# First tokens and key weights in 4 KB rows, four places for normalised keys, a ring of 21 weight slots, and the engines' orders to match

## The diff under test

The tokens come as four transfers of two tiles (4 KB a partition) instead of eight, and the key weights of the first three pairs as one item each instead of two halves. The order of the first products follows them, and 38 warming matmuls stand ahead instead of 24. Normalised keys have 4 buffers instead of 8; the ring has 21 slots instead of 19, and 3 instead of 5 slots open where the keys stood. The lists of stages of all three engines are reordered, so the items are also loaded in another order; the squares of QN (`qsq`), which stood before the first four query items on ScalarE, stand after three of them. In the diff two plans are cut to the parts spoken of.

```diff
 FIRST_PAIRS = 3
-FIRST = [(0, 0), (0, 1), (1, 0), (1, 1), (0, 2), (1, 2), (2, 0), (2, 1), (2, 2), (0, 3), (1, 3), (2, 3)]
-FIRST += [(a, k) for k in range(4, KT) for a in range(FIRST_PAIRS)]
+FIRST = [(a, k) for a in range(2) for k in range(4)] + [(a, k) for a in range(2) for k in (4, 5)]
+FIRST += [(2, k) for k in range(6)] + [(a, k) for k in (6, 7) for a in range(FIRST_PAIRS)]
...
 PE_PLAN = [
-    ("first",), ("q", 0, 0), ("stats",), ("q", 0, 1), ("q", 0, 2), ("q", 0, 3), ("sums", 0), ("v", 0, 0), ("sums", 1),
-    ("v", 0, 1), ("k", 3), ("v", 0, 2), ("q", 1, 0), ("sums", 2), ("v", 0, 3), ("turn", 0), ("sums", 3), ("q", 1, 1),
-    ("q", 1, 2), ("k", 4), ("v", 1, 0), ("scores", 0), ("q", 1, 3), ("sums", 4), ("k", 5), ("turn", 1), ("scores", 1),
-    ("v", 1, 1), ("tails", 0), ("v", 1, 2), ("v", 1, 3), ("sums", 5), ("scores", 2), ("k", 6), ("tails", 1), ("k", 7),
-    ("mix", 0), ("sums", 6), ("scores", 3), ("tails", 2), ("scores", 4), ("sums", 7), ("mix", 1), ("tails", 3), ("mix", 2),
-    ("scores", 5), ("wo", 0, 0), ("tails", 4), ("mix", 3), ("scores", 6), ("tails", 5), ("mix", 4), ("scores", 7),
-    ("tails", 6), ("mix", 5), ("wo", 0, 1), ("wo", 0, 2), ("mix", 6), ("tails", 7), ("mix", 7), ("wo", 0, 3), ("wo", 1, 0),
+    ("first",), ("q", 0, 0), ("q", 0, 1), ("q", 0, 2), ("stats",), ("v", 0, 0), ("q", 0, 3), ("sums", 0), ("v", 0, 1),
+    ("v", 0, 2), ("sums", 1), ("q", 1, 0), ("v", 0, 3), ("sums", 2), ("k", 3), ("q", 1, 1), ("q", 1, 2), ("sums", 3),
+    ("turn", 0), ("k", 4), ("v", 1, 0), ("k", 5), ("sums", 4), ("scores", 0), ("q", 1, 3), ("v", 1, 1), ("sums", 5),
+    ("tails", 0), ("scores", 1), ("v", 1, 2), ("scores", 2), ("k", 6), ("tails", 1), ("turn", 1), ("v", 1, 3), ("sums", 6),
+    ("scores", 3), ("mix", 0), ("k", 7), ("tails", 2), ("mix", 1), ("scores", 4), ("tails", 3), ("mix", 2), ("sums", 7),
+    ("scores", 5), ("tails", 4), ("mix", 3), ("scores", 6), ("tails", 5), ("mix", 4), ("scores", 7), ("wo", 0, 0),
+    ("tails", 6), ("mix", 5), ("wo", 0, 1), ("tails", 7), ("mix", 6), ("wo", 0, 2), ("mix", 7), ("wo", 0, 3), ("wo", 1, 0),
     ("wo", 1, 1), ("wo", 1, 2), ("wo", 1, 3),
 ]
...
 ACT_PLAN = [
-    ("const",), ("th", 0), ("sq", 0), ("fhi", 0, 0), ("th", 1), ("sq", 1), ("fhi", 1, 0), ("th", 2), ("sq", 2),
-    ("fhi", 2, 0), ("th", 3), ("sq", 3), ("fhi", 0, 1), ("th", 4), ("sq", 4), ("fhi", 1, 1), ("th", 5), ("sq", 5),
-    ("fhi", 2, 1), ("th", 6), ("sq", 6), ("th", 7), ("sq", 7), ("xoh",), ("qsq",), ("hi", "q", 0, 0), ("hi", "q", 0, 1),
...
+    ("const",), ("th", 0), ("th", 1), ("sq", 0), ("fhi", 0, 0), ("fhi", 0, 1), ("th", 2), ("th", 3), ("fhi", 1, 0),
+    ("fhi", 1, 1), ("sq", 1), ("th", 4), ("th", 5), ("fhi", 2, 0), ("fhi", 2, 1), ("th", 6), ("th", 7), ("sq", 2),
+    ("sq", 3), ("sq", 4), ("xoh",), ("hi", "q", 0, 0), ("sq", 5), ("hi", "q", 0, 1), ("sq", 6), ("hi", "q", 0, 2), ("qsq",),
...
 DVE_PLAN = [
...
-    ("lo", "wo", 1, 1), ("mixl", 0), ("ksql", 7), ("ms", 6), ("soft", 3), ("kn", 6), ("ms", 7), ("mixl", 1), ("soft", 4),
-    ("kn", 7), ("mixl", 2), ("soft", 5), ("mixl", 3), ("lo", "wo", 1, 2), ("soft", 6), ("mixl", 4), ("soft", 7),
-    ("mixl", 5), ("lo", "wo", 1, 3), ("mixl", 6), ("mixl", 7),
+    ("lo", "wo", 0, 1), ("kn", 6), ("mixl", 0), ("lo", "wo", 0, 2), ("lo", "wo", 0, 3), ("soft", 3), ("ksql", 7),
+    ("mixl", 1), ("lo", "wo", 1, 0), ("soft", 4), ("ms", 7), ("mixl", 2), ("soft", 5), ("kn", 7), ("mixl", 3),
+    ("lo", "wo", 1, 1), ("soft", 6), ("mixl", 4), ("soft", 7), ("mixl", 5), ("lo", "wo", 1, 2), ("lo", "wo", 1, 3),
...
+FIRST_HI = {(a, h): n + 1 for n, (_, a, h) in enumerate(s for s in ACT_PLAN if s[0] == "fhi")}
+FIRST_LO = {(a, h): n + 1 for n, (_, a, h) in enumerate(s for s in DVE_PLAN if s[0] == "flo")}
...
-A_SLOTS, K_SLOTS, Z_SLOTS = 3, 8, 2
-
-RAW_SLOTS, HI_SLOTS = 19, 6
+A_SLOTS, K_SLOTS, Z_SLOTS = 3, 4, 2
+
+RAW_SLOTS, HI_SLOTS = 21, 6
 
 ROOMS = {
     "TOKEN": (8, max(USED["k", PAIRS - 1], USED["v", 3, 1])),
-    "KEY": (5, DONE_BEFORE["scores", PAIRS - 1]),
+    "KEY": (3, DONE_BEFORE["scores", PAIRS - 1]),
     "VALUE0": (2, DONE_BEFORE["mix", PAIRS // 2 - 1]),
...
-            def load_tokens(k):
-                sp.dma_start(XT[:, k, :], xt_in[:, k, :]).then_inc(xt_loaded[k], 16)
-
-            def load_first(a, h):
-                sp.dma_start(raw(("k", a))[:, half(h)], w_in[a][:, half(h)]).then_inc(first_loaded[FIRST_PAIRS * h + a], 16)
+            def load_tokens(n):
+
+                sp.dma_start(XT[:, 2 * n:2 * n + 2, :], xt_in[:, 2 * n:2 * n + 2, :]).then_inc(xt_loaded[n], 16)
+
+            def load_first(a):
+                sp.dma_start(raw(("k", a)), w_in[a]).then_inc(first_loaded[a], 16)
 
             sp.dma_start(VEC[:], vec_in).then_inc(vec_loaded, 16)
-            load_tokens(0)
-            load_first(0, 0)
-            for n in range(1, FIRST_PAIRS):
-                load_tokens(n)
-                load_first(n, 0)
-            for n in range(FIRST_PAIRS):
-                load_tokens(FIRST_PAIRS + n)
-                load_first(n, 1)
-            for k in range(2 * FIRST_PAIRS, KT):
-                load_tokens(k)
+            for a in range(FIRST_PAIRS):
+                load_tokens(a)
+                load_first(a)
+            load_tokens(FIRST_PAIRS)
             sp.dma_start(XOT[:], xq_t_in).then_inc(xq_t_loaded, 16)
             for name in ITEMS[FIRST_PAIRS:]:
                 load(name)
-                if name == ("q", 0, 1):
+                if name == ITEMS[FIRST_PAIRS + 1]:
                     sp.dma_start(QN[:], xq_in).then_inc(xq_loaded, 16)
...
-                keep_warm(24, bank(0))
+                keep_warm(38, bank(0))
                 for a, k in FIRST:
                     pe.wait_ge(hl_done, k + 1)
-                    pe.wait_ge(first_lo, FIRST_PAIRS * (k // 4) + a + 1)
+                    pe.wait_ge(first_lo, FIRST_LO[a, k // 4])
```

More of the change, by code:

```diff
@@ L62 @@
 ACT_PLAN = [
[11 rows of a table removed]
-    ("log", 3), ("prob", 2), ("rk", 6), ("log", 4), ("mixh", 1), ("rk", 7), ("prob", 3), ("mixh", 2), ("log", 5),
-    ("hi", "wo", 1, 2), ("prob", 4), ("mixh", 3), ("log", 6), ("prob", 5), ("mixh", 4), ("log", 7), ("prob", 6),
-    ("mixh", 5), ("hi", "wo", 1, 3), ("mixh", 6), ("prob", 7), ("mixh", 7),
[11 rows of a table added]
+    ("mixh", 1), ("hi", "wo", 1, 1), ("log", 4), ("prob", 3), ("mixh", 2), ("log", 5), ("rk", 7), ("prob", 4), ("mixh", 3),
+    ("log", 6), ("prob", 5), ("mixh", 4), ("log", 7), ("hi", "wo", 1, 2), ("prob", 6), ("mixh", 5), ("hi", "wo", 1, 3),
+    ("prob", 7), ("mixh", 6), ("mixh", 7),
 ]
 DVE_PLAN = [
-    ("tl", 0), ("flo", 0, 0), ("tl", 1), ("add", 1), ("flo", 1, 0), ("tl", 2), ("add", 2), ("flo", 2, 0), ("tl", 3),
-    ("add", 3), ("flo", 0, 1), ("tl", 4), ("add", 4), ("flo", 1, 1), ("tl", 5), ("add", 5), ("flo", 2, 1), ("tl", 6),
[9 rows of a table removed]
-    ("kn", 7), ("mixl", 2), ("soft", 5), ("mixl", 3), ("lo", "wo", 1, 2), ("soft", 6), ("mixl", 4), ("soft", 7),
-    ("mixl", 5), ("lo", "wo", 1, 3), ("mixl", 6), ("mixl", 7),
-]
+    ("tl", 0), ("tl", 1), ("flo", 0, 0), ("flo", 0, 1), ("tl", 2), ("tl", 3), ("flo", 1, 0), ("flo", 1, 1), ("add", 1),
+    ("tl", 4), ("tl", 5), ("flo", 2, 0), ("flo", 2, 1), ("tl", 6), ("tl", 7), ("xos",), ("add", 2), ("xol",), ("add", 3),
[8 rows of a table added]
+    ("mixl", 1), ("lo", "wo", 1, 0), ("soft", 4), ("ms", 7), ("mixl", 2), ("soft", 5), ("kn", 7), ("mixl", 3),
+    ("lo", "wo", 1, 1), ("soft", 6), ("mixl", 4), ("soft", 7), ("mixl", 5), ("lo", "wo", 1, 2), ("lo", "wo", 1, 3),
+    ("mixl", 6), ("mixl", 7),
+]
+FIRST_HI = {(a, h): n + 1 for n, (_, a, h) in enumerate(s for s in ACT_PLAN if s[0] == "fhi")}
+FIRST_LO = {(a, h): n + 1 for n, (_, a, h) in enumerate(s for s in DVE_PLAN if s[0] == "flo")}
 GU_ORDER = [(u, i) for h in range(2) for u in range(3) for i in (2 * h, 2 * h + 1)]
@@ L360, in build @@
         scale_loaded, xown_loaded, xq_loaded, xq_t_loaded = sem("scale_loaded"), sem("xown_loaded"), sem("xq_loaded"), sem("xq_t_loaded")
-        xt_loaded = [sem(f"xt_loaded{i}") for i in range(KT)]
-        first_loaded = [sem(f"first_loaded{i}") for i in range(2 * FIRST_PAIRS)]
+        xt_loaded = [sem(f"xt_loaded{n}") for n in range(KT // 2)]
+        first_loaded = [sem(f"first_loaded{a}") for a in range(FIRST_PAIRS)]
         raw_full = [sem(f"raw_full{s}") for s in range(RAW_SLOTS + sum(count for count, _ in ROOMS.values()))]
@@ L521, in first_hi_half @@
             def first_hi_half(a, h):
-                act.wait_ge(first_loaded[FIRST_PAIRS * h + a], 16)
+                act.wait_ge(first_loaded[a], 16)
                 nc.scalar.activation(high(("k", a))[:, half(h)], raw(("k", a))[:, half(h)], ACT.Copy).then_inc(first_hi, 1)
             def tokens_hi(k):
-                act.wait_ge(xt_loaded[k], 16)
+                act.wait_ge(xt_loaded[k // 2], 16)
                 if k == 0:
@@ L764, in first_lo_half @@
             def first_lo_half(a, h):
-                dve.wait_ge(first_hi, FIRST_PAIRS * h + a + 1)
```

(1 more changed line is left out.)

## What the kernel has to compute

```python
D_MODEL, SEQ, DEPTH, N_HEADS, HEAD_DIM, D_FF = 1024, 512, 2, 16, 64, 2816

def stick_breaking_attention(h, w_qkv, q_gain, k_gain, w_o):
    qkv = einsum('bsd,de->bse', h, w_qkv).reshape(B, S, 3, N_HEADS, HEAD_DIM)
    q, k = rmsnorm(qkv[:, :, 0], q_gain), rmsnorm(qkv[:, :, 1], k_gain)     # per head
    v = qkv[:, :, 2]
    z = q . k / sqrt(HEAD_DIM)                      # strictly causal mask
    tail = sum of log_sigmoid(-z) over the later keys before t
    a = where(mask, exp(log_sigmoid(z) + tail), 0)
    return (a @ v) @ w_o

def reference(x, ...):
    for i in range(DEPTH):
        h = rmsnorm(x, mix_norm[i])
        if i == 0: x = x + stick_breaking_attention(h, attn_w_qkv[0], attn_q_norm[0], attn_k_norm[0], attn_w_o[0])
        else:      x = x + multiscale_pool_mixer(h, pool_w[0], pool_scale[0])
        h = rmsnorm(x, ffn_norm[i])
        g, u = split(h @ ffn_w_gu[i])
        x = x + (silu(g) * u) @ ffn_w_down[i]
    return x
```

## Where the time went without the edit

| | |
|---|---|
| median of 3 runs | 355.02 us (354.96 to 359.24) |
| profiled execution, its time | 357.05 us |
| its span, slowest core (core 4) | 355.3 us |
| spans of the cores 0 to 7 | 351.6, 354.9, 335.6, 337.7, 355.3, 349.7, 337.0, 333.8 us |
| their mean granted clocks | 0.891, 0.901, 0.984, 0.984, 0.897, 0.900, 0.985, 0.991 |
| PE, DVE, ACT busy (core 4) | 336.7 us (95%), 188.4 (53%), 182.9 (51%) |
| waits of PE in 140 to 172 us for ACT, DVE | 1.2 us (L1118 for A), 0.6 (L1147 for A), 0.6 (L1131 for SPL), 1.2 (L1009 for OTL) |
| HBM read | 90.48 MB, 255 GB/s over the span |

### Profiler output for the unedited kernel

One profiled execution on the slowest core, in us unless ns is written; L12 is line 12 of the kernel. 1 busy time (PEld: TensorE's weight loads), 2 busy tenths in 40 slices (PEclk: granted clock), 3 DMA queues, 4 the chain that ended last, 5 costly groups with the idle time before them and its releaser, 6 DMA issues.

```text
span 355.3 us, 4271 instructions; the slowest of 8 cores (333.8 to 355.3 us)
## 1 busy us (share of the span) xinstructions
PE 336.7 (95%) x1549; PEld 226.9 (64%) x1549; DVE 188.4 (53%) x281; ACT 182.9 (51%) x292; POOL 4.0 (1%) x18
## 2 busy tenths in 40 slices
PE   7987999999999999899898999999999899999992
PEld 4765778778888888897565666666666643334330
DVE  2775860357353057976277999999995320010000
ACT  5749651357452175874359978878884122111000
POOL 4000000000000000000000000000000000000000
PEclk9986888888888888888599999999999989999998
DMA  6999994228110061987999999999999999999971
GB/s 162 251 288 351 339 335 143 102 79 338 59 59 2 0 259 49 294 323 208 314 341 342 332 320 304 355 334 342 327 321 336 335 341 332 312 346 325 358 260 33
DMA packets 26756, 91.03 MB, mean 256 GB/s; under 512 B 3304, under 2 KB 3664, under 8 KB 26736
## 3 DMA queue, kind: packets, MB, share of 16 engines
q1 hardware_dynamic: 26736, 90.76, 77.8%
HBM read 90.48 MB, written 0.26 MB: 255 GB/s over the span
## 4 chain that ended last, share of the span: by engine, by line
PE 83%; ACT 4%; SPq 4%; DMA 3%; DVE 3%; issue 1%; DVEq 0%; ACTq 0%
PE PS L1009 19%; PE PS L1010 18%; PE PS L1011 18%; PE PS L1289 10%; PE PS L1324 5%; DMA QN<-in_x_q 3%; PE PS L1118 2%; PE PS L1147 2%; SPq L434 2%; DVE RAW_LOW L757 1%; SPq L437 1%; PE PS L1309 1%; PE PS L1245 1%; PE PS L1131 1%; ACT HIGH_LOW L514 1%
## 5 line engine op out<-in xcount | busy, mean ns | idle before, releaser
L757 DVE TENSOR_TENSOR RAW_LOW<-RAW,HIGH_LOW 128x1024 fp32r<-128x1024 f32 x62 | 73.3, 1220 | 23.5 <-ACT HIGH_LOW L514 23.4
L514 ACT ACTIVATE HIGH_LOW<-RAW 128x1024 fp32r<-128x1024 f32 x62 | 62.5, 1050 | 23.9 <-PE PS L1011 23.8
L1009 PE MATMUL PS<-HIGH_LOW,HT 128*80 128x512 f32 x104 | 42.6, 409 | 3.1 <-DVE RAW_LOW L757 3.1
L1011 PE MATMUL PS<-HIGH_LOW,HT 128*80 128x512 f32 x104 | 41.9, 403 | 0.0
L1009 PE MATMUL PS<-HH,HIGH_LOW 128*128 128x512 f32 x64 | 27.8, 434 | 3.1 <-DVE RAW_LOW L766 1.9
L1010 PE MATMUL PS<-RAW_LOW,HT 128*80 128x512 f32 x70 | 28.4, 406 | 0.0
L1009 PE MATMUL PS<-HIGH_LOW,HH 128*128 128x512 f32 x64 | 28.0, 438 | 0.0
L1010 PE MATMUL PS<-RAW_LOW,HH 128*128 128x512 f32 x64 | 27.7, 433 | 0.0
L1011 PE MATMUL PS<-HIGH_LOW,HL 128*128 128x512 f32 x64 | 27.7, 433 | 0.0
L1011 PE MATMUL PS<-HH,RAW_LOW 128*128 128x512 f32 x64 | 27.1, 424 | 0.0
L1010 PE MATMUL PS<-HL,HIGH_LOW 128*128 128x512 f32 x64 | 27.1, 424 | 0.0
(11 more groups left out here) (193 smaller groups left out, 577.5 us busy)
## 6 DMA issues: line engine op xcount, KB each, us to landing
RAW<-in_weights SPq DMA_DIRECT2D x98, 512.0 KB, 13.4
TOKEN<-in_weights SPq DMA_DIRECT2D x32, 512.0 KB, 15.1
KEY<-in_weights SPq DMA_DIRECT2D x15, 512.0 KB, 12.0
VALUE<-in_weights SPq DMA_DIRECT2D x12, 512.0 KB, 12.5
HIGH<-in_weights SPq DMA_DIRECT2D x6, 512.0 KB, 20.5
XT<-in_x_t SPq DMA_DIRECT2D x8, 256.0 KB, 8.6
RAW<-in_weights SPq DMA_DIRECT2D x6, 256.0 KB, 8.0
XOT<-in_x_q_t SPq DMA_DIRECT2D x1, 320.0 KB, 9.0
```

What stands on the lines that cost most here:

```text
L514: nc.scalar.activation(high(name), raw(name), ACT.Copy).then_inc(w_hi, 1)
L757: nc.vector.tensor_tensor(low(name), raw(name), high(name).bitcast(F32), ALU.subtract).then_inc(w_lo, 1)
L1009: nc.tensor.matmul(out_, lh, rh, start=start, stop=False)
L1011: return nc.tensor.matmul(out_, ll, rh, start=False, stop=stop)
```

## On the chip

Change in run time: -5.5%.

The median of six executions is 349.6 us (335.23 to 366.73), beside 354.99 us (354.58 to 359.24) for the kernel before. The ratio is taken from the fast executions alone, the two of 335.2 and 335.4 us against those of the kernel before near 354.9 us, which had none faster; it is 0.9447, with a 95% interval from 0.9406 to 0.9487. The prediction was 351.0 us, with a range of 346.5 to 355.5 us: the median of 349.6 us lies in it, the 335.3 us on which the ratio rests do not.

What follows compares the result with a forecast made beforehand. The prediction took TensorE, busy for 95% of the span and held back by loads at the start, as the bound. It summed 355.0 - 3.1 (start) - 1.0 (attention) = 350.9 us and predicted 351.0 us, range 346.5 to 355.5 us.

Steps and rivals of the forecast that it cites:

- The clock, which the forecast let fall at 20 us "as before": First three key pairs on TensorE: 45 of 72 matmuls at 0.227 us, the rest at 0.263 us after 20 us.
- 4 KB rows that come at 333 GB/s: First loads, 3.7 MB: at the later rate 512 KB take 1.6 us, last tokens land near 15 us, not 20.
- a start that gains 3.1 us: TensorE's start: real work from 9.7 us without a gap, query items near 27.1 us, 3.1 us before 30.21.
- A new order that saves 1 us in the attention: Attention's score stages: of about 4 us of TensorE idle, the new order saves 1 us.
- The ring of 21, by which the transfers too come 3.1 us earlier: End of kernel: two more slots filled in the quiet middle leave 1.05 MB less for afterwards, 3.1 us at 333 GB/s.
- The way to a slower kernel: Score stages: new waits of 6 us or more, ending at 358 us; slower by over 2% had chance 0.06.
- the sum of 4.1 us: Whole kernel: forecast gains of 3.1 us at the start and 1.0 us in the attention, taken from 355.0 us.

## Looking back

### Why the prediction was wrong

**Main cause of the measured outcome.** About 15 of the 19.6 us between 335.3 and 354.9 us are TensorE's granted clock, and about 5 us are the change. In one and the same comparison the new kernel took 335.2 us with all cores at a mean clock of 0.98 to 1.00 and 349.8 us with all eight at 0.91. The old kernel, whose executions in the first comparison all took 354.6 us or more, took 341.2 to 346.5 us in nine of eleven executions on a chip that let all its cores run at 0.96 or more, and there the new one took 337.1 to 339.1 us: a ratio of 0.9855 (0.9802 to 0.9909). On a chip where most cores had a mean clock of 0.89 to 0.91 the new one took 353.06 us and the old one 357.34 us, 0.9897 (0.9828 to 0.9966), and on another, with cores at 0.95 and 0.91, 352.13 and 357.5 us. At like clocks the change is thus worth 4 to 6 us between the medians, and 3 to 5 us as a mean over cores at like clocks. These come from the new order of the stages: the attention, from the first query item to the turn of its output, took 129.6 us before and 124.1 us after on cores at full clock, still 124.7 us with either the old start or the old ring put back, and 131.4 us with the new start and the old order. The ring of 21 slots kept some 3 us of them from being lost to late weights on one chip, and under 1 us on another.

**The clock, which the forecast let fall at 20 us "as before": the step that failed.** The forecast took the clock of the one profiled execution as a property of the kernel. It started from 355.0 us and had no term for the clock, which was worth 14.6 us (349.8 against 335.2 us for the new kernel). In that execution four cores stood at 0.98 to 0.99 with spans of 333.8 to 337.7 us beside four at 0.89 to 0.90 with 349.7 to 355.3 us, for the same program. That difference of 18 us between the slowest core of either group (355.3 and 337.7 us) was readable, and it should have been a second case with a chance of its own, near 335 us. The median of all six executions, 349.6 us, came close to the forecast only because four of them had held cores. The level of 0.81 is neither of TensorE's two levels (1.2 and 2.4 GHz); it came between 19 and 21 us on cores 0, 1, 4 and 5 and went only near 180 us. The Trainium skill, "TensorE: Matmul & The Clock Gate", in its part 1, describes a peak-current limiter that takes a whole die to 13/16 of 2.4 GHz once three of its cores run dense matmuls; 13/16 is 0.8125 and agrees with the 0.81, but in this trace it is pairs of cores that are held, two of the four on each die, and here the measurement decides. Other executions agree with the page on the die: in one of the old kernel all four cores of a die had a mean of 0.80 to 0.81 (375.3 to 378.6 us).

Whether the new kernel meets the low level more seldom is open. In the first comparison it escaped in 2 of 6 executions and the old one, by its times, in none of 6. On the chip with full clocks both escaped in most executions (5 of 6 and 9 of 11), on the two other chips neither did in any, and with the old start put back the new kernel escaped in 5 of 6 executions on the chip with full clocks. What the record does show is that the chip weighs far more than the kernel.

**4 KB rows that come at 333 GB/s, and a start that gains 3.1 us: failed.** On the same core rows of 4 KB brought 180 GB/s in the first 10 us and rows of 2 KB 174 GB/s; from 10 to 20 us it was 315 and 312. So the size of the rows is not what makes the first figure low. In the first 2 us the queue moved next to nothing with either (2 and 1 GB/s); why the next 8 us stayed at 188 to 252 GB/s is open. The forecast had the first product at 9.7 us, right behind 38 warming matmuls of 0.22 us each. That it began at 9.71 us on one core is luck: the 38 took 6.68 us and not 8.4, and a wait of 1.77 us for the first weights came between. Gaps of 1.2 us followed where none was expected. The query items began at 28.3 and 28.5 us on average (at 26.7 us the earliest core) where 27.1 was forecast, 0.7 to 0.9 us earlier than the 29.2 us of before, and with the old start put back at 29.2. In time it is worth nothing that can be seen: the new kernel with the old start took 338.7 us where the new one took 338.6 us, and the old kernel with the new start alone took 358.9 us against 357.3 us, slower by 0.06 to 0.8%, as the waits of the old order stay and one of 1.5 us is added (7.5 us in all on one core).

**A new order that saves 1 us in the attention: right in kind, too small in size.** It saved 5. The waits of TensorE on one core at full clock fell from 6.1 to 2.3 us, and a stretch of 6 us before the output product, in which TensorE had idled 1.75 us and its clock then fell to means of 0.70 and 0.73, stayed at 1.00. The forecast had read the waits off a core held at 0.81, where they summed to 3.6 us: while TensorE is slowed, the engines it waits for have more time. On cores at full clock the old kernel had 5.7 to 6.1 us.

**The ring of 21, by which the transfers too come 3.1 us earlier: this held on one chip of two.** TensorE came to the pooling stage 6.4 us earlier at full clock, and the last weights set a limit close behind: waits ahead of the last products rose from 1.1 to 2.6 and 3.9 us. With the ring put back to 19 slots they were 5.4 us, the stretch from pooling to the end took 79.0 us instead of 75.6 or 76.7, and the kernel took 356.3 us instead of 353.1 us. The forecast of 3.1 us for two items more, loaded in the slack, fits these 3.2 us. On another chip the same edit cost 1.0 us with ranges that overlap: there one core that was looked at still had a mean clock of 0.85 from 220 to 260 us, and TensorE waited 0 to 0.6 us for the last weights.

**The way to a slower kernel** was new waits from four places for keys and late normalisation. None came: no wait for normalised keys is in the trace of the new kernel.

That the sum of 4.1 us was close to the 4 to 6 us at like clocks is luck, as two errors cancel: 3.1 and 1.0 us were forecast for start and attention, under 1 and 5 us were found.

### What to carry to other kernels

Look at the granted clock of every core before a profile is used as the base of a sum: when the same program has cores at 0.99 and at 0.90, read the waits from a core at full clock, and give the other clock a case of its own. A change of 1% in a kernel like this can be measured only on one chip at like clocks, since 15 us of clock stand against 5 us of change. When an engine is brought forward, look what follows it: on one chip the kernel was 4.3 us ahead of the old one with the two new slots and 1.1 us without them, on another 5.4 and 4.4 us.

### What the runs showed of the hardware

- A granted clock of 0.81 from about 20 to 180 us, with shorter falls to the lower level within it, came in pairs of cores: 0 and 1, 4 and 5 in the profiled execution of the old kernel, while their neighbours on the same die had 0.98 or more. Their spans were 14 to 19 us longer than the mean of the four at full clock (349.7 to 355.3 us against 336.0 us).
- Chips differ. On one, the old kernel ran with all cores at 0.96 or more in nine of eleven executions; on another never in thirteen. A few executions had cores at a mean clock of 0.80 to 0.84 and took 367 to 381 us, with old and new kernel.
- A fall to the lower level of 1.2 GHz is a different thing: it lasts some us and comes core by core. In the old kernel's profiled execution cores 2, 3 and 6 had it between 145 and 161 us (0.70 and 0.73 as means of 3 us on core 2), and core 7, which idled as long, did not. In the new one core 3 had it from 135 to 145 us (0.53 and 0.50, the "67" in its PEclk line), after 5 us in which TensorE was busy for 4.05; core 2 was busy for 3.87 of the same kind of 5 us and kept 1.00. Core 3 so became the slowest with 333.7 us.
- At the start of the queue rows of 2 and of 4 KB gave 174 and 180 GB/s over the first 10 us, on one core.
